# A load that no longer waits, a factor held in PSUM, and sixteen small sums placed behind the sums of squares

**Profile.** One profiled execution on the slowest core, in us unless ns is written; L12 is line 12 of the kernel. 1 busy time (PEld: TensorE's weight loads), 2 busy tenths in 40 slices (PEclk: granted clock), 3 DMA queues, 4 the chain that ended last, 5 costly groups with the idle time before them and its releaser, 6 DMA issues.

```text
span 2542.6 us, 33829 instructions
## 1 busy us (share of the span) xinstructions
PE 2499.6 (98%) x11958; PEld 2028.0 (80%) x11958; DVE 1134.4 (45%) x1660; ACT 585.2 (23%) x1006; POOL 1787.5 (70%) x816
## 2 busy tenths in 40 slices
PE   8999999999999999999999999989999999899999
PEld 6877788788888787778878888868888788688887
DVE  7764423644454756442364445746138722311100
ACT  3233312311110323331231111132224520211100
POOL 6766777688888576677768888736353467588887
PEclk9999999999999999999999999999999999999999
DMA  4222223233355222222323335411122222233233
GB/s 142 91 83 82 83 91 99 67 99 99 109 203 185 75 91 83 80 86 91 98 101 99 97 109 199 166 51 59 50 67 84 74 79 97 69 97 99 94 117 104
DMA packets 70208, 250.84 MB, mean 99 GB/s; under 512 B 8304, under 2 KB 8432, under 8 KB 70000
## 3 DMA queue, kind: packets, MB, share of 16 engines
q1 hardware_dynamic: 66528, 239.69, 28.9%
q10 hardware_dynamic: 3600, 9.99, 1.1%
HBM read 247.56 MB, written 2.10 MB: 98 GB/s over the span
## 4 chain that ended last, share of the span: by engine, by line
PE 90%; issue 4%; DVE 3%; POOL 2%; DMA 1%; ACT 0%; SPq 0%; POOLq 0%; DVEq 0%; ACTq 0%
PE bank L488 23%; PE bank L484 22%; PE bank L485 22%; PE bank L430 4%; PE bank L432 4%; PE bank L431 4%; PE bank L796 1%; POOL w_hi L399 1%; PE bank L1149 1%; PE bank L821 1%; PE bank L805 1%; POOL w_lo L402 1%; PE bank L1133 1%; DMA w_raw<-weights 1%; PE bank L1123 1%
## 5 line engine op out<-in xcount | busy, mean ns | idle before, releaser
L399 POOL TENSOR_TENSOR w_hi<-w_raw,one 128x1024 fp32r<-128x1024 f32 x405 | 780.8, 1928 | 714.5 <-PE bank L488 438.7
L402 POOL TENSOR_TENSOR w_lo<-w_raw,w_hi 128x1024 fp32r<-128x1024 f32 x405 | 1008.3, 2490 | 31.8
L484 PE MATMUL bank<-act_hi,w_hi 128*128 128x512 f32 x1808 | 714.8, 395 | 2.9 <-POOL w_hi L399 2.7
L485 PE MATMUL bank<-act_lo,w_hi 128*128 128x512 f32 x1808 | 705.8, 390 | 0.0
L488 PE MATMUL bank<-act_hi,w_lo 128*128 128x512 f32 x1872 | 464.3, 389 | 0.0
L488 PEld LDWEIGHTS bank<-act_hi,w_lo 128*128 128x128 f32 x1872 | 350.8, 188 | 73.6 <-issue 1.0
L484 PEld LDWEIGHTS bank<-act_hi,w_hi 128*128 128x128 f32 x1808 | 340.5, 188 | 81.2 <-issue 9.4
L485 PEld LDWEIGHTS bank<-act_lo,w_hi 128*128 128x128 f32 x1808 | 340.7, 188 | 73.6 <-issue 3.8
L484 PE MATMUL bank<-f_hi,w_hi 128*128 128x512 f32 x528 | 207.2, 392 | 1.4 <-POOL w_hi L399 1.3
L485 PE MATMUL bank<-f_lo,w_hi 128*128 128x512 f32 x528 | 205.6, 389 | 0.0
L488 PE MATMUL bank<-f_hi,w_lo 128*128 128x512 f32 x528 | 131.8, 390 | 0.0
(11 more groups left out here) (447 smaller groups left out, 3524.9 us busy)
## 6 DMA issues: line engine op xcount, KB each, us to landing
w_raw<-weights SPq DMA_DIRECT2D x405, 512.0 KB, 3.4
mod_raw<-mods SPq DMA_DIRECT2D x48, 512.0 KB, 4.5
bias<-bias ACTq DMA_DIRECT2D x8, 512.0 KB, 4.1
resid<-x SPq DMA_DIRECT2D x8, 256.0 KB, 5.3
out<-resid ACTq DMA_DIRECT2D x8, 256.0 KB, 4.4
params<-params ACTq DMA_DIRECT2D x2, 534.5 KB, 4.1
ctx_raw<-ctx ACTq DMA_DIRECT2D x1, 1024.0 KB, 4.9
second<-second ACTq DMA_DIRECT2D x1, 972.5 KB, 6.9
```

The lines of the kernel that those rows point to most:

```text
L399: nc.gpsimd.tensor_tensor(w_hi[:, j, :], w_raw[:, j, :], one[:, 0:1].to_broadcast([P, 1024]), ALU.mult)\
L402: nc.gpsimd.tensor_tensor(w_lo[:, j, :], w_raw[:, j, :], w_hi[:, j, :].bitcast(F32), ALU.subtract).then_inc(blocks_split, 1)
L484: mm(out, w_hi[:, slot, tile * P:tile * P + P], rows_hi, start=start, stop=False)
L485: mm(out, w_hi[:, slot, tile * P:tile * P + P], rows_lo, start=False, stop=False)
```

**Old kernel.**

| | before |
|---|---|
| median of 3 runs | 2545.27 us (2544.14 to 2551.4) |
| profiled execution: its time, its span | 2544.38 us, 2542.6 us |
| PE busy | 2499.6 us (98%) |
| POOL busy | 1787.5 us (70%) |
| DVE busy | 1134.4 us (45%) |
| ACT busy | 585.2 us (23%) |
| mean granted PE clock | 0.992 |

**Task.**

```python
def rmsnorm_2(x, g):
    xf = x.astype(jnp.float32)
    y = xf * lax.rsqrt(jnp.mean(xf * xf, axis=-1, keepdims=True) + NORM_EPS)
...
        f = (jax.nn.silu(h @ w_ffn_gate[l]) * (h @ w_ffn_up[l])) @ w_ffn_down[l]
        x = x + rmsnorm(f, g_post_ffn[l])
...
        mod = jax.nn.silu(c) @ w_mod[layer] + b_mod[layer]
        mod_c = jax.nn.silu(c_ctx) @ w_mod[layer] + b_mod[layer]
...
        h = modulate(rmsnorm_2(x, norm1_g[layer]), sh1, sc1)
        hc = modulate(rmsnorm_2(ctx, norm1_g[layer]), sh1c, sc1c)
```

**Modification.** It has three parts. The swap matrix is loaded right behind the last modulation chunk's load, with no wait for `mod_used`. The context's norm factor `rstd_row_c` goes to the second half of `bank[6]`, which `context_scaled` then reads. The sixteen modulation sums 8 to 23, which stood between the sums of squares of the new x, stand behind them and behind the products of `zc0` and `zc1`, with one filler after them in place of four; the first `act_lo` waits for them, `mod_sb` and `gain2` are formed behind `act_lo`, and PE waits for them before the second swapped product, which is the first to write `bank[5]` again.

```diff
-        root_row_c, rstd_row_c = tmp[:, 3, 0:CTX], tmp[:, 3, CTX:2 * CTX]
+        root_row_c = tmp[:, 3, 0:CTX]
...
-            sp.wait_ge(mod_used, 24 * DEPTH + 4)
             sp.dma_start(swap, io["swap"]).then_inc(swap_loaded, 16)
...
                     pe.wait_ge(mod_used, 24 * DEPTH + 4)
-                    for k in range(KT):
-                        x_norm_sum(2 * l + 2, k)
-                        if k < 5:
-                            mod_sums(8 + 3 * k, 3)
-                        elif k == 5:
-                            mod_sums(23, 1).then_inc(mods_done, 1)
+                    x_norm_sums(2 * l + 2)
...
-            for _ in range(4):
-                mm(bank[6][:, :], ones, resid[:, 0, :], start=True, stop=True)
+            mod_sums(8, 16).then_inc(mods_done, 1)
+            mm(bank[6][:, :], ones, resid[:, 0, :], start=True, stop=True)
...
             both(2, "kg1", "kgc1", 0)
+            pe.wait_ge(mod_ready, DEPTH + 1)
             swapped("ks", 1, "kg")
...
-                    v.scalar_tensor_tensor(ctx_raw[:, k, :], ctx_raw[:, k, :], gain1_c[:, k:k + 1], rstd_row_c,
-                                           ALU.mult, ALU.mult).then_inc(ctx_t, 1)
+                    v.scalar_tensor_tensor(ctx_raw[:, k, :], ctx_raw[:, k, :], gain1_c[:, k:k + 1],
+                                           bank[6][:, CTX:2 * CTX], ALU.mult, ALU.mult).then_inc(ctx_t, 1)
...
-                        v.reciprocal(rstd_row_c, root_row_c).then_inc(ctx_rstd, 1)
+                        v.reciprocal(bank[6][:, CTX:2 * CTX], root_row_c).then_inc(ctx_rstd, 1)
...
-                    dve.wait_ge(mods_done, l + 1)
-                    did(v.tensor_copy(mod_sb[:, 1, 8:24], bank[5][:, 8:24]))
-                    did(v.tensor_tensor(mod_sb[:, 1, 8:24], mod_sb[:, 1, 8:24], sec(S_BM + 40, 16), ALU.add))
-                    v.scalar_tensor_tensor(gain2[:, :], mod(M_SCALE2, 0, 8), 1.0, sec(S_N2, 8), ALU.add, ALU.mult)\
-                        .then_inc(mod_ready, 1)
...
-            dve.wait_ge(mod_ready, DEPTH + 1)
-
             def apply_mod(a, gain, shift):

                 def low(k):
+                    if a == 2 * DEPTH and k == 0:
+                        dve.wait_ge(mods_done, DEPTH)
...
             apply_mod(2 * DEPTH, gain1, M_SHIFT1)
+            did(v.tensor_copy(mod_sb[:, 1, 8:24], bank[5][:, 8:24]))
+            did(v.tensor_tensor(mod_sb[:, 1, 8:24], mod_sb[:, 1, 8:24], sec(S_BM + 40, 16), ALU.add))
+            v.scalar_tensor_tensor(gain2[:, :], mod(M_SCALE2, 0, 8), 1.0, sec(S_N2, 8), ALU.add, ALU.mult)\
+                .then_inc(mod_ready, 1)
+            dve.wait_ge(mod_ready, DEPTH + 1)
```

**Effect.** The edit hardly moved the run time (-0.23%).

| | before | changed |
|---|---|---|
| median of 20 runs | 2545.34 us (2539.99 to 2551.67) | 2540.59 us (2529.51 to 2545.41) |
| ratio | | 0.9977, 95% interval 0.9967 to 0.9988 |
| the same comparison again (8 runs of the changed kernel) | 2546.05 us | 2536.70 us, 0.9964 (0.9951 to 0.9977) |
| span of the profiled execution | 2542.6 us | 2540.2 us |

The account below looks back on a forecast made before the run. PE (98% busy) was bound by a 7.52 us wait for B2's split and the low clock after it. 8.2 + 3.1 - 2.3 - 0.9 = 8.1 us gave 2536.3, placed at 2536.8; eight in ten 2533.0 to 2541.0.

Parts of the forecast that it names:

- The factor: Eight context products (L1852) on DVE: with the norm factor in PSUM no hold by POOL, 3.5 us in all.
- R: Reference mark from the results: start of the identity transpose for the norm (L448 before, L447 changed); marks count from it.
- the edit of the factor does nothing: Rival at L1852: they keep 10.8 us, T about 1659.8, the swap's edit alone carries the forecast time; no chance of its own.
- T: End of the norm's broadcast L470, 1667.89 before; forecast 1659.7, 8.2 us earlier.
- The swap: SP's queue: B2's weights issued near 1643.9, split ready near 1653.6, so PE's 7.52 us wait is gone.
- How many hc_lo fit the gaps: Eight L1861 on DVE beside POOL's splits: the eighth held to 1656.2, norm's spread ready at 1658.75 instead of 1656.97.
- DVE isn't held: Rival: one more L1861 fits a gap, T 1.8 us earlier, 0.7 of the first fall saved: 2534.3 us; chance 0.12.
- a first fall of the clock: PE's clock falling around the narrow sums and context products before L470: 0.9 us lost, bounds 0 and 1.8.
- X: End of the last sum of squares L475, 1682.96 before; forecast T + 12.0, a further 3.1 us earlier.
- The clock behind X: Sixteen modulation sums in one piece on PE lower the clock, giving 2.3 us back (1.4 to 3.0).
- E: Mark from the results: end of the first 48 latent products on PE, R + 49.2 in the kernel before.
- Something later gives it back: Rival behind the passage: splits meet DVE's long scans otherwise, time about 2543 us; chance 0.05.

Follow-up runs that it names:

- two per square: Changed kernel with two of the sixteen modulation sums behind each of the eight sums of squares, and four fillers again; ratio to before 0.9965.
- all sums between: Changed kernel with the sixteen modulation sums back between the sums of squares (three behind each of five, one behind the sixth), four fillers; ratio to before 0.9973.

**Why the prediction held, and where a step missed.**

- **The factor.** Eight products in 3.22 us (3.5 forecast), L1684 done at R - 10.6 (R - 10.5). The moved hold on hc_lo is there, with up to 2.62 us for one. The rival in which the edit of the factor does nothing put T at 1659.8, R + 8.4, by the swap's edit alone; the kernel with that edit alone has T at R + 10.6, so the factor is worth 3.9 us at T.
- **The swap.** Chunk 23 went out at R - 8.9, B2's weights at R - 7.5, POOL began at R - 2.5: the forecast to 0.1 us. The split ended at R + 1.9, 0.3 before the forecast.
- **How many hc_lo fit the gaps: missed.** I let one through in the last gap and had the eighth held to R + 4.8. Two went through, at 1659.03 and 1659.43. PE had freed POOL at about 1659.5, the second of them was under way by then, and it ended at R + 3.0, unheld. So the norm's spread wasn't late (R + 5.5, not R + 7.3), and T gained 9.7 instead of 8.2. This was the rival "DVE isn't held", with the one more hc_lo that it names, and little decided it: the last hc_lo started 0.17 us ahead of POOL's next split (1659.60). The price of 0.9 for a first fall of the clock is gone with it: the clock stayed at 1.00 from R to X.
- **The squares.** X is T + 12.3 (12.0), a gain of 2.7 instead of 3.1.
- **The clock behind X.** It fell, with PE never idle. E stands 20.8 and 19.1 us behind X in the two profiles, 17.7 before: 3.0 and 1.4 us back, the two ends of the range around 2.3. The Trainium skill, "TensorE: Matmul & The Clock Gate", section "Why this matters for your kernels", names idle gaps between bursts of matmuls as what lowers the clock. Here PE was busy for 4.00 of the 4.00 us from 1679 to 1683, in which the clock fell, so such a gap isn't the only cause.
- **The sum.** Forecast 8.1 us against the profiled execution; the passage shows 9.5 and 11.1 at E, and 7.9 behind the second low stretch of the first profile. The steps missed by +1.5 us (T), +0.9 (the first fall), -0.4 (the squares) and -0.7 or +0.9 (the clock behind X). The measured differences are 5.9 (3.1 to 8.4) and 9.2 (5.9 to 12.5). The time of 2536.8 was 3.8 below the first median and 0.1 above the second. The first, 2540.59, lies above the forecast's own range (2534.5 to 2539.5) and 0.4 inside the one for eight in ten. "Faster by over 0.3%", which had 0.58, can't be decided: 0.23% and 0.36%.
- **What is lost behind the passage.** The measured gain is smaller than that of the passage at E for the changed kernel and for each of the nine others that were made from it or from the kernel before, by 1.4 to 5.7 us (the kernels of one round share their runs of the kernel before). From E to the end of the span the two profiles of the kernel before took 841.9 and 842.1 us, the eleven others 841.8 to 849.9, the longest ones those with a low clock near 1910 to 1930. So something that the sum doesn't have gives part of the gain back; the rival that has it, "Something later gives it back", had 0.05, and its mechanism isn't shown either. Whether an edit brings it about or chance isn't shown. That the time came out near the forecast is in part luck: the passage gained more than was forecast, and the rest of the kernel gave some of it back.

What I hadn't seen is a second low stretch at L906, about 3 us long and from R + 43.2 on in the first profile of the changed kernel. ACT reads the second product of k_g behind it; from its timeline in the changed kernel:

```profile
1711.44 0.60 ACT L1323 ACTIVATE tmp<-bank 128x512 f32<-128x512 f32 x1 [10.21 <-PE bank L431]
```

That is 54.5 us behind R; before, it stood at 1713.82, 62.4 behind R. The gain of 9.5 at E is 7.9 here. No low stretch stands there in either profile of before, and eight of the thirteen profiles have one: both of the changed kernel, and also those with the swap alone, with the sums alone and with two per square, but not the one with all sums between. The edits alone don't sort them, and I ran nothing to settle it.

**What to carry to other kernels.**

A load queued behind a wait that isn't its own can hold back all that follows in that queue; look at what stands behind the waiting instruction, not at its own size. When an engine is freed of a contention, find out which of its later instructions now run beside the other engine: here 7.6 us were won in one place and 7.1 paid in another, which was free only since DVE had slack there, 1.94 us of idle time before the norm among it. Small matmuls that are moved out of a mixed stretch can cost the clock although PE stays busy, so price them with what follows at half speed: here the third part of the change, which moved them, gained nothing that could be measured. And a gain in a passage of 50 us isn't yet a gain of the kernel: compare the passage and the whole.

**What the runs showed of the hardware.**

- A DVE instruction with two SBUF inputs that met a POOL instruction ended about 0.3 us behind it (an hc_lo at 1659.11, the split at 1658.83) and took up to 2.62 us for 0.47; with one of the inputs in PSUM it took 0.47 to 0.48 in all eight cases.
- POOL gave way too: the split of B2 into w_lo took 2.44 us in the changed kernel, with an hc_lo held behind the first half of the split, and 2.34 in the kernel with the swap's edit alone, with none; and the w_hi of the next block, begun at 1659.60 with the hc_lo of 1659.43 under way, took 2.05 where the one before took 1.89.
- The granted clock fell from 1.00 to 0.50 (2.4 to 1.2 GHz) with PE busy throughout: among or behind the one-column sums, and in the second half of some 3.8 us of 32-row products (L906) or up to 0.7 us behind them. The place differs between executions of one kernel (X + 3.7 and X + 5.4 in the changed kernel).
- C and T stand at the same place to 0.01 us in all eight profiles with both first edits, R + 4.16 and R + 6.72, while R itself differs by 11 us between them.
